# Third buffers for decode's keys and values, page numbers in registers, and an early first pair of heads

### What does this kernel compute?

```python
# one request group; for decode k, v, cum begin with the 512 past rows
k_past = cache_k[page_table].reshape(8, 512, 16, 64)      # likewise v_past, lf_past
cum = cumsum(concatenate([lf_past, lf_new], axis=1), axis=1)
q = (hn @ fa_wq).reshape(bsz, t, 16, 64)
s = einsum('bqhd,bkhd->bhqk', q, k) / 8 + cq[..., None] - ck   # cq, ck: cum at query, key
p = softmax(where(k_pos <= q_pos, s, -inf))
out = einsum('bhqk,bkhd->bqhd', p, v).reshape(bsz, t, 1024) @ fa_wo
x = x + (1 + g1) * out                                    # then the FFN and the last norm
```

### Which lines change?

Keys and values of a request get three buffers each; two of the key buffers lie over X, so X returns after the last request's scores and not near the end of the attention, and the third value buffer takes the place of the second key buffer. A buffer is loaded when the request three before has used it. The page numbers are read from the table once, while the attention runs, and stay in registers of SyncE. The keys and values of the first pair of heads are loaded during the query projection, and that pair's queries as soon as their part of q_split is written; VectorE writes the constant rows of that pair's buffers inside the projection and those of the other two sets behind the first head's softmax. The first scores wait for the two PSUM slots and not for the end of the query stores. In the attention, the two weighings that belonged to two steps are done together at every second step. Some of VectorE's preparation for decode moves from the last heads to the second. The list of semaphores, which gains kb_in2 and vb_in2, is left out below.

```diff
@@ -289,7 +289,7 @@
     a = Area(O_HN + KT * TB, O_R3)
-    VB = [a(f"VB{e}", [P, NPG, D]) for e in range(2)]
+    VB = [a(f"VB{n}", [P, NPG, D]) for n in range(2)]
     OS = a("OS", [P, 2 * P])
...
@@ -298,8 +298,10 @@
     VST = w2("VST", [P, KT, TS])
+    x = Area(O_X, O_HN)
+    KB = [KB0] + [x(f"KB{n}", [P, NPG, KT, PAGE]) for n in (1, 2)]
     b = Area(O_R3 + KT * TB, O_W)
-    KB = [KB0, b("KB1", [P, NPG, KT, PAGE])]
+    VB.append(b("VB2", [P, NPG, D]))
     VN = b("VN", [TS, D])
...
@@ -394,53 +396,68 @@
+        pages = []
+
         def past_logs(k):
-            for g in range(NPG):
-                page = sp.value_load(I["page_table"][0:1, k * NPG + g:k * NPG + g + 1], min_val=0,
-                                     max_val=I["cache_k"].shape[0] - 1)
+            pages.append([sp.value_load(I["page_table"][0:1, k * NPG + g:k * NPG + g + 1], min_val=0,
+                                        max_val=I["cache_k"].shape[0] - 1) for g in range(NPG)])
+            for g, page in enumerate(pages[k]):
                 sp.dma_start(LFP[16 * k:16 * k + 16, g * PAGE:(g + 1) * PAGE],
-        sp.wait_ge(S["const_rows"], 1)
-        sp.wait_ge(S["x_kept"], 16)
-        for n in range(2):
-            sp.wait_ge(S[f"v_out{n}"], KT // 2 * 16 + 16)
-            sp.wait_ge(S[f"split_out{n}"], KT * 64 + 64)
-        sp.wait_ge(S["q_ready"], 2)
-        sp.dma_start(MKS[:], I["mask_new"]).then_inc(S["sconst"], 16)
-
-        def pages(k):
-
-            return [sp.value_load(I["page_table"][0:1, k * NPG + g:k * NPG + g + 1], min_val=0,
-                                  max_val=I["cache_k"].shape[0] - 1) for g in range(NPG)]
-
-        def keys(k):
-            for g, page in enumerate(pages(k)):
-                sp.dma_start(KB[k % 2][:, g, :, :], I["cache_k"][page]).then_inc(S[f"kb_in{k % 2}"], 16)
-
-        def values(k):
-            for g, page in enumerate(pages(k)):
-                sp.dma_start(VB[k % 2][:, g, :], I["cache_v"][page]).then_inc(S[f"vb_in{k % 2}"], 16)
-
-        def head_in(h):
+        def key_parts(h):
             n = h % 4
-            if h > 3:
-                sp.wait_ge(S["s_ready"], 16 * (h // 2 - 1))
-            for t, rows, src in ((Q1, 0, QSC[h, 0]), (K1, 0, KSC[h, 0]), (Q1, HD, QSC[h, 0]), (K1, HD, KSC[h, 1]),
-                                 (Q2, 0, QSC[h, 1]), (K2, 0, KSC[h, 0])):
+            for t, rows, src in ((K1, 0, KSC[h, 0]), (K1, HD, KSC[h, 1]), (K2, 0, KSC[h, 0])):
                 sp.dma_start(t[n][rows:rows + HD, :].bitcast(F32), src).then_inc(S[f"kq_in{n}"], 16)
             sp.dma_start(Q2[n][HD + 2:LOGS, :].bitcast(F32), NCS[h]).then_inc(S[f"kq_in{n}"], 16)
+
+        def query_parts(h):
+            n = h % 4
+            for t, rows, src in ((Q1, 0, QSC[h, 0]), (Q1, HD, QSC[h, 0]), (Q2, 0, QSC[h, 1])):
+                sp.dma_start(t[n][rows:rows + HD, :].bitcast(F32), src).then_inc(S[f"kq_in{n}"], 16)
+        sp.wait_ge(S["x_kept"], 16)
+        sp.wait_ge(S["const_rows"], 1)
+        for n in range(2):
+            sp.wait_ge(S[f"v_out{n}"], KT // 2 * 16 + 16)
+            sp.wait_ge(S[f"split_out{n}"], KT // 2 * 64 + 64)
+        for h in range(2):
+            key_parts(h)
+        values_in(0)
+        sp.wait_ge(S["split_out0"], (KT // 2 + 1) * 64 + 64)
+        for h in range(2):
+            query_parts(h)
+        sp.wait_ge(S["q_ready"], 2)
+        for n in range(2):
+            sp.wait_ge(S[f"split_out{n}"], KT * 64 + 64)
+        sp.wait_ge(S["const_rows"], 2)
+        sp.dma_start(MKS[:], I["mask_new"]).then_inc(S["sconst"], 16)
+
+        def keys(k):
+            for g, page in enumerate(pages[k]):
+                sp.dma_start(KB[k % 3][:, g, :, :], I["cache_k"][page]).then_inc(S[f"kb_in{k % 3}"], 16)
+
+        def values(k):
+            for g, page in enumerate(pages[k]):
+                sp.dma_start(VB[k % 3][:, g, :], I["cache_v"][page]).then_inc(S[f"vb_in{k % 3}"], 16)
+
+        def head_in(h):
+            if h > 3:
+                sp.wait_ge(S["s_ready"], 16 * (h // 2 - 1))
+            query_parts(h)
+            key_parts(h)
+
         for pair in range(KT):
-            head_in(2 * pair)
-            head_in(2 * pair + 1)
-            values_in(pair)
+            if pair:
+                head_in(2 * pair)
+                head_in(2 * pair + 1)
+                values_in(pair)
             if pair > 1:
...
@@ -449,21 +466,23 @@
         sp.wait_ge(S["s_ready"], 16 * (KT - 1))
-        sp.dma_start(X[:], XSC).then_inc(S["x_again"], 16)
-
-
+        keys(1)
+        keys(2)
         sp.wait_ge(S["s_ready"], 16 * KT)
         sp.wait_ge(S["weighed"], STEP0[GROUPS])
-        keys(1)
-        for k in range(2, NB):
-            sp.wait_ge(S["sc_psum"], k - 1)
+        values(2)
+        for k in range(3, NB):
+            sp.wait_ge(S["sc_psum"], k - 2)
             keys(k)
-            sp.wait_ge(S["sc_o"], k - 1)
+            sp.wait_ge(S["sc_o"], k - 2)
             values(k)
         sp.wait_ge(S["sc_psum"], NB)
-        weights(UNITS_1, UNITS_2, False)
+        for u in range(2):
+            sp.dma_start(WRAW[:, u, :], I["wstream"][UNITS_1 + u]).then_inc(S[f"w_raw{u}"], 16)
+        sp.dma_start(X[:], XSC).then_inc(S["x_again"], 16)
+        weights(UNITS_1 + 2, UNITS_2 - 2, False)
...
@@ -747,7 +766,7 @@
             e = k % 2
-            pe.wait_ge(S[f"kb_in{e}"], 64 * (k // 2 + 1))
+            pe.wait_ge(S[f"kb_in{k % 3}"], 64 * (k // 3 + 1))
             pe.wait_ge(S["qx_ready"], k + 1)
...
@@ -755,7 +774,7 @@
                         pe.matmul(PS[rows, o + g * PAGE:o + (g + 2) * PAGE], QX[e][:, 32 * p:32 * p + 32],
-                                  KB[e][:, g:g + 2, p, :], start=(f == 0), stop=False, skip_group_check=True)
+                                  KB[k % 3][:, g:g + 2, p, :], start=(f == 0), stop=False, skip_group_check=True)
                 for j in range(4):
...
@@ -781,12 +800,12 @@
             pe.wait_ge(S["sc_pt"], k + 1)
-            pe.wait_ge(S[f"vb_in{k % 2}"], 64 * (k // 2 + 1))
+            pe.wait_ge(S[f"vb_in{k % 3}"], 64 * (k // 3 + 1))
             for g in range(NPG + 1):
                     if g < NPG:
-                        mm = pe.matmul(PS[rows, 3072:3328], PTS[:, g, rows], heads(VB[k % 2][:, g, :], j), start=(g == 0),
+                        mm = pe.matmul(PS[rows, 3072:3328], PTS[:, g, rows], heads(VB[k % 3][:, g, :], j), start=(g == 0),
                                        stop=False, skip_group_check=True)
...
@@ -802,7 +821,8 @@
-        pe.wait_ge(S["q_ready"], 2)
+        for u in range(2):
+            pe.wait_ge(free[u].sem, free[u].now() + 1)
         for a in range(4):
...
@@ -812,10 +832,12 @@
                     scores(g + 1, a, e)
-                if i < 2 and g:
-                    weigh(g - 1, STEPS[(g - 1) % 2] - 2 + i)
-                if i > 1:
-                    weigh(g, i - 2)
+                if i == 1 and g:
+                    for x in (2, 1):
+                        weigh(g - 1, STEPS[(g - 1) % 2] - x)
+                if i > 1 and i % 2:
+                    for x in (3, 2):
+                        weigh(g, i - x)
                 if g == GROUPS - 1 and i == 1:
...
@@ -1117,6 +1139,8 @@
             act.wait_ge(S["weighed"], STEP0[g + 1])
+            if g == 0:
+                act.wait_ge(S["const_rows"], 2)
             for n in range(2):
...
@@ -1556,21 +1580,21 @@
         norm(3, sums=False)
-        with rounds(dve, KT // 2, {ready[0]: 1, ready[1]: 1, k_hi: 4}):
+        def rows_of_ones(sets):
+
+            rows = slice(HD, LOGS)
+            for s in sets:
+                for x, c in ((K2[s], -1.0), (Q2[s], 1.0)):
+                    ins = TSC(x[rows, :], ONES[rows, 0:1].broadcast_to([LOGS - HD, SEQ]), c, None, ALU.mult)
+            ins.then_inc(S["const_rows"], 1)
+
+        for s in range(2):
+            queries_low(s)
+        dve.wait_ge(S["x_kept"], 16)
+        rows_of_ones((0, 1))
+        with rounds(dve, KT // 2 - 1, {ready[0]: 1, ready[1]: 1, k_hi: 4}):
             for s in range(2):
                 queries_low(s)
-
-
-        dve.wait_ge(S["q_ready"], 2)
-        for n in range(2):
-            dve.wait_ge(S[f"split_out{n}"], KT * 64 + 64)
-        chain(dve.memset(OF[:, :, SEQ:S0], 0.0))
-        dve.wait_ge(S["x_kept"], 16)
-        rows = slice(HD, LOGS)
-        for s in range(4):
-            for x, c in ((K2[s], -1.0), (Q2[s], 1.0)):
-                ins = TSC(x[rows, :], ONES[rows, 0:1].broadcast_to([LOGS - HD, SEQ]), c, None, ALU.mult)
-        ins.then_inc(S["const_rows"], 1)
...
@@ -1602,6 +1626,11 @@
             inverse(0, 3, e)
+        dve.wait_ge(S["q_ready"], 2)
+        for n in range(2):
+            dve.wait_ge(S[f"split_out{n}"], KT * 64 + 64)
+        dve.memset(OF[:, :, SEQ:S0], 0.0)
+        rows_of_ones((2, 3))
         def queries(k):
...
@@ -1619,8 +1648,6 @@
             chain(dve.tensor_copy(req(CUMS[:, PAST:KEYS]), CN[:].unsqueeze(1).broadcast_to([P, NB, TD])))
```

(20 more changed lines are left out.)

### What does the profiler show before the change?

The page is one execution under the profiler, slowest core; times in us unless marked ns, Lnnn a source line. Parts: engine busy times, 40 slices in busy tenths (PEclk is TensorE's granted clock), DMA queues, the critical chain, the costliest instruction groups (busy, mean ns, idle before and its releaser), DMA issues.

```text
span 3616.7 us, 49888 instructions
## 1 busy us (share of the span) xinstructions
PE 3219.7 (89%) x18800; PEld 2873.3 (79%) x18800; DVE 1408.1 (39%) x2101; ACT 949.2 (26%) x1531; POOL 1117.7 (31%) x571
## 2 busy tenths in 40 slices
PE   8999998969999999986997688853869999999985
PEld 2249795959999999985997666631769999999985
DVE  2322727254444343445103155521244344343444
ACT  1112616044122122123113154421134122131222
POOL 0013131623333333332332154411423333333331
PEclk9999999989999999998999899976989999999997
DMA  8661112211111111110443553534211111111111
GB/s 299 235 208 42 40 46 76 65 40 41 47 41 46 41 46 41 46 35 28 158 142 135 132 114 91 156 140 169 87 30 46 42 46 42 45 42 45 42 45 55
DMA packets 77048, 295.30 MB, mean 82 GB/s; under 512 B 13104, under 2 KB 14512, under 8 KB 69536
## 3 DMA queue, kind: packets, MB, share of 16 engines
q1 hardware_dynamic: 63216, 244.51, 21.9%
q10 hardware_dynamic: 13744, 49.61, 4.0%
HBM read 253.98 MB, written 40.10 MB: 81 GB/s over the span
## 4 chain that ended last, share of the span: by engine, by line
PE 66%; DVE 6%; issue 5%; SPq 4%; ACT 2%; DMA 2%; POOL 0%; DVEq 0%; ACTq 0%; POOLq 0%
PE PS L545 58%; SPq L414 3%; PE PS L743 2%; PE PS L726 2%; PE PS L710 1%; DVE TN L1244 1%; DVE HL L1253 1%; PE PS L711 1%; ACT PX L1113 1%; DMA KB<-in_cache_k 1%; PE PS L571 0%; DMA X<-in_xT 0%; DVE ACC L1221 0%; PE PS L757 0%; SPq L419 0%
## 5 line engine op out<-in xcount | busy, mean ns | idle before, releaser
L483 POOL TENSOR_TENSOR WH<-WRAW,ZERO 128x1024 fp32r<-128x1024 f32 x214 | 408.3, 1908 | 2057.6 <-ACTq L872 1214.8
L545 PE MATMUL PS<-HH,WH 128*128 128x342 f32 (+1 forms) x3384 | 757.2, 332 | 101.7 <-DVE HL L1253 94.0
L545 PE MATMUL PS<-HL,WH 128*128 128x342 f32 (+1 forms) x3384 | 755.0, 331 | 0.0
L545 PE MATMUL PS<-HH,WL 128*128 128x342 f32 (+1 forms) x3384 | 751.5, 330 | 0.0
L545 PEld LDWEIGHTS PS<-HH,WH 128*128 128x128 f32 x3384 | 600.7, 190 | 116.2 <-issue 68.2
L545 PEld LDWEIGHTS PS<-HL,WH 128*128 128x128 f32 x3384 | 605.9, 190 | 0.2
L545 PEld LDWEIGHTS PS<-HH,WL 128*128 128x128 f32 x3384 | 604.1, 190 | 1.9
L486 POOL TENSOR_TENSOR WL<-WRAW,WH 128x1024 fp32r<-128x1024 f32 x214 | 545.9, 2551 | 16.8
L1470 DVE SCALAR_TENSOR_TENSOR FC<-FU,FCW,FC 128x1026 f32<-128x1026 f32 x96 | 242.4, 2525 | 593.3 <-ACT FC L976 593.3
L545 PE MATMUL PS<-AH,WH 128*128 128x342 f32 (+1 forms) x1152 | 257.9, 332 | 23.3 <-DVE AL L1488 23.3
L545 PE MATMUL PS<-AL,WH 128*128 128x342 f32 (+1 forms) x1152 | 256.2, 331 | 0.0
(11 more groups left out here) (261 smaller groups left out, 3595.0 us busy)
## 6 DMA issues: line engine op xcount, KB each, us to landing
WRAW<-in_wstream SPq DMA_DIRECT2D x214, 512.0 KB, 3.6
MWA<-in_mod_w SPq DMA_DIRECT2D x28, 1024.0 KB, 4.9
MWB<-in_mod_w SPq DMA_DIRECT2D x28, 1024.0 KB, 4.9
KB<-in_cache_k SPq DMA_DIRECT2D x32, 512.0 KB, 5.1
VB<-in_cache_v SPq DMA_DIRECT2D x32, 512.0 KB, 4.8
Q<-q_split SPq DMA_DIRECT2D x48, 256.0 KB
K<-k_split SPq DMA_DIRECT2D x48, 256.0 KB
out_kv<-STG ACTq DMA_DIRECT2D x16, 545.0 KB, 2.9
```

Source lines behind the costliest of these rows:

```text
L483: pool.tensor_tensor(WH[:, u, :], WRAW[:, u, :], ZERO[:].broadcast_to([P, UNIT]), ALU.add).then_inc(hi.sem, 1)
L545: mm = pe.matmul(PS[:, o:o + hi - lo], lhs(n), rhs[:, k, lo:hi], start=first and n == 0 and m == 0, stop=last and n == len(kts) - 1 and m ...
```

### How fast was the old version?

| | |
|---|---|
| time, median of 3 runs (lowest, highest) | 3617.52 us (3615.71, 3619.7) |
| the profiled execution: own time, span | 3618.12 us, 3616.7 us |
| TensorE busy in the span; granted clock, mean share of full | 89%; 0.95 |
| TensorE busy, 2050 to 2100 us (start of attention); clock | 23.29 of 50 us; 0.57 |
| TensorE busy, 2150 to 2200 us (amid attention); clock | 44.44 of 50 us; 1.00 |
| TensorE busy, 2450 to 2500 us (amid decode); clock | 17.69 of 50 us; 0.66 |
| highest DMA rate in a slice of 6.25 us, 2330 to 2580 us | 412 GB/s |

### What was expected?

TensorE waits in two stretches, the hand-over to the attention and decode, where its own 10.1 us or the transfers' 11 us per request then bound. Sum: 3617.5 - 26 - 78 = 3513 us, range 3490 to 3535.

### Did it help?

Faster: a run takes 3.9% less time than it did.

The kernel takes 3478.54 us (3475.87 to 3481.11) where it took 3618.61 us: a ratio of 0.9611, 95% interval 0.9595 to 0.9628, 140 us less. The spans of the two profiled executions differ by 137.0 us (3616.7 and 3479.7). Five landmarks divide the way there into four stretches. The first is the last low half of the queries, at 2045.50 us before and at 2046.63 after. The next three are ScalarE's taking of a group's output (OF). The attention does not go head by head, as the text ahead has it: each of its 16 groups works on two heads, a pair, with half of their query tiles, so that two groups make a pair of heads. The last landmark is the first matmul of the output projection.

What follows compares the result with a forecast made beforehand.

Steps and rivals of the forecast that it cites:

- main cause: Decode: SyncE reads each page number from memory again before keys and before values; one request's scores start 24.22 us after the last's.
- decode: Eight decode requests: registers and three buffers leave about 7 of 84.5 us of TensorE's waits for keys, gain 78 us.
- weighing in pairs: Attention's steps: weighing two tiles at every second step was taken as 0, within 8 us.
- the hand-over from the query projection to the attention: Last low half of queries to first score: 29.6 us shrinks to about 1, some 3 return; gain about 26 us.
- TensorE's own work and handshakes in decode: Each decode request: 24.22 us period with 14.1 us waiting for keys, so about 10.1 us, which becomes the bound unless transfers do.
- 11 us for the transfers: Each decode request: 4.2 MB takes 10.2 us at 412 GB/s, the highest rate of a slice; estimated 11 us at a sustained rate.
- some 3 us that were forecast: Start of the attention: some 3 us return where VectorE writes the other constant rows behind the first softmax.
- the one way to a slower kernel: Attention: paired weighing delays copies of turned weights over 1 us in 112 steps, costs some 112 us, time 3625; slower 0.03.
- X's return behind decode: Residual stream's return moves behind decode, beside the first output projection; no wait of that projection expected.

### Why the time fell by 140 us and not by the 104 that were forecast

The forecast was 3513 us, from 3490 to 3535; the kernel took 3478.5. Its direction and its main cause were right, and the time fell below its range. Of the terms of its sum, decode gained 98.0 us and not 78, weighing in pairs 12.5 us and not 0, and the hand-over from the query projection to the attention 20.0 us and not 26; another 7.7 us came from the last three groups of the attention (a group is half of the query tiles of a pair of heads), for which it had no term. The step that failed by most is the one that took TensorE's own work and handshakes in decode as fixed at 10.1 us per request: with the waits gone they took 7.1 us.

**The main cause: SyncE read each page number from memory twice more in decode.** Decode, from the last group's output to the first matmul of the output projection, fell from 173.4 to 75.4 us, 98.0 of the 137 us by which the profiled spans differ. With page numbers in registers alone, two buffers kept, it took 87.8 us (85.6 less), and the kernel 3541.4 us where the kernel before took 3621.6 beside it. With the page numbers read again in the kernel after, third buffers kept, decode took 150.2 us, 74.8 more than in the kernel after. So the registers are worth 74.8 to 85.6 of the 98.0 us. The rest, from 87.8 to 75.4 us, came with the third buffers; but these two kernels differ in the attention too, and the third buffers were not added alone to the registers. Before, SyncE's instructions for page numbers were these (min, median, max ns; first and last start in us):

```profile
L414 SPq TENSOR_LOAD <-in_page_table_ptr x64: 813/825/4544, 2275.7 to 2538.9; - x64
L414 SPq TENSOR_LOAD <-in_page_table x64: 452/458/797, 2278.1 to 2539.8; - x64
```

The two loads of one number have medians of 0.825 and 0.458 us, and the first behind a group of issues takes up to 4.5 us; four numbers and four issues took some 12 us, and a request needs that for keys and again for values: 24 us, the pace that the kernel before had. The Trainium skill (DMA: Bandwidth & Descriptors, "Latency and other measured facts") gives a floor of about 600 ns for such a load. The 0.458 us here lies below that, and the 4.5 us far above; here the measured times decide.

**The step that failed: TensorE's own time per request was taken as fixed.** The forecast took 10.1 us per request for TensorE's work and handshakes, set 11 us for the transfers against it, and so left 7 of the 84.5 us of waits for keys: a gain of 78 us. The first scores of the second and of the eighth request, before and then after:

```profile
2401.74 1.94 PE L757 MATMUL PS<-KB,QX 128*32 128x256 f32 x16 [8.02 <-issue]
...
2537.26 1.94 PE L757 MATMUL PS<-KB,QX 128*32 128x256 f32 x16 [15.39 <-DMA KB<-in_cache_k]
```
```profile
2353.39 1.07 PE L776 MATMUL PS<-KB,QX 128*32 128x256 f32 x16
...
2400.14 1.76 PE L776 MATMUL PS<-KB,QX 128*32 128x256 f32 x16 [4.37 <-DMA KB<-in_cache_k]
```

These six steps took 135.5 us before and 46.8 after. The waits for keys in them fell from 84.5 to 8.1 us, 76.4 us less. The rest of the time fell from 51.0 to 38.6 us, another 12.4 us that the forecast did not have. Its 10.1 us were one period of 24.22 us less the mean of six waits; over all six steps the rest was 8.5 us each. And they were read at a low clock. The windows amid decode (length; busy us of PE, PEld, DVE, ACT, POOL; granted clock, DMA share, GB/s), before and after:

```profile
2384.00:2556.00 172.00, 66.05 (x824) 32.73 (x824) 27.15 (x95) 31.26 (x81) 22.75 (x10) 0.70 0.48 177
```
```profile
2345.00:2385.00 40.00, 33.06 (x545) 17.74 (x545) 18.34 (x65) 18.40 (x47) 9.53 (x4) 0.96 1.01 401
2385.00:2405.00 20.00, 12.04 (x188) 6.29 (x185) 3.47 (x12) 5.47 (x13) 4.69 (x2) 0.91 0.87 355
```

TensorE was busy for 66 of 172 us before, at a granted clock of 0.70, and for 33 of 40 us after, at 0.96 (means of the two levels of 1.2 and 2.4 GHz; 1.00 is the upper one). So a matmul of queries with cached keys (min, median, max ns) went from 634 to 379 ns:

```profile
L757 PE MATMUL PS<-KB,QX x256: 379/634/636, 2371.5 to 2540.5; 128*32 128x256 f32 x128
```
```profile
L776 PE MATMUL PS<-KB,QX x256: 378/379/634, 2331.8 to 2403.2; 128*32 128x256 f32 x128
```

With the page reads put back into the kernel after, the clock between the same two scores was 0.70, and the rest of the time 46.2 us instead of 38.6. So 7.6 of the 12.4 us go with the reads; for the others the runs show no single cause.

That the waits fell by nearly the 78 us that were forecast is luck, as the forecast had the transfers set a pace of 11 us from the start. In the kernel after, keys of three requests and values of two had been asked for before the attention ended. So the second and the third of the six steps took 7.1 us without a wait for keys, and only the last three requests waited for them, 0.8, 3.0 and 4.4 us. With registers but two buffers, the last five steps did take 11.35 us on average. The transfers of the kernel after ran at 401 GB/s meanwhile. The Trainium skill (HBM Reference, "Specifications (TRN2)") says that a core streaming alone gets about 425 GB/s. The trace, with its 401, comes near to that.

**One wait was left out.** Between the last output of the attention and the second request's scores 9.2 us were saved, from 18.7 to 9.5; TensorE's wait of 8.0 us there was not in the forecast's sum. It too goes back to the reads. Before, SyncE read the four page numbers for these keys only behind the attention, from 2384.12 us on, and asked for the keys at 2394.00. With the numbers in registers alone the stretch took 10.6 us, though the keys were still asked for behind the attention. With the keys asked for ahead, but the numbers read again, it took 9.6 us. So either change alone is enough. The 9.2 us and the 76.4 and 12.4 above add up to decode's 98.0.

**The hand-over to the attention gave 20 us, not 26.** The forecast read the first score at 2075.13 us, 29.6 us after the last low half of the queries. That was the second head's. The first head's scores had started at 2067.43, 21.9 us after it, as the timeline of the kernel before shows:

```profile
2067.43 0.77 PE L710 MATMUL PS<-K,Q 128*128 128x512 f32 x1 [24.07 <-DMA Q<-logs]
...
2075.13 0.79 PE L710 MATMUL PS<-K,Q 128*128 128x512 f32 x1 [5.52 <-DMA Q<-logs]
```

So 7.7 us of the gap had already been in use. The first score now starts 0.6 us after the last low half, which gains 21.3 us. From it to the first group's output 48.6 us pass instead of 47.3, so only 1.3 of the some 3 us that were forecast return, although the constant rows that moved behind the first softmax took 5.1 us on VectorE (2063.18 to 2068.29) and TensorE waited 2.84 us for a copy behind them. No run undid the early loads alone. But from the last low half to the first group's output it took 71.3 us with registers alone, and 47.9 and 48.7 us in the two runs that kept the early loads.

**Weighing in pairs is a gain, not a nought, and not the risk that it was named as.** The forecast held 0 within 8 us, and saw in it the one way to a slower kernel. With single weighings put back, the twelve groups in the middle took 12.7 us more and the kernel 10 to 13, and a pair of heads 35.95 us instead of 34.17 at the same clock. TensorE's weighing matmuls kept it busy for 9.4 instead of 11.3 us per pair of heads, while the mean length of one hardly changed (320 and 326 ns). A pair of heads has 7 runs of weighings between turnings where it had 14; by the 1.78 us saved, an estimate is 0.25 us for each run less. Why a run costs that, the measurements don't show.

**The last three groups gained 7.7 us, which the forecast didn't have at all.** It is not the weighing: with single weighings they took 42.2 us, where the kernel after took 43.1. Most of it, 5.1 us, lies in the second of the three stretches between outputs. There VectorE's preparation for decode had stood, which moved to the second group of the attention. In both kernels with it in the old place, the one before and the one with registers alone, this stretch took 23.8 and 23.6 us at a granted clock of 0.86; in the three with it moved it took 18.8 to 18.9 us at 1.00. Over the last three groups of the kernel before, TensorE waited for VectorE's copies of turned weights:

```profile
PE PS L726 <- DVE PT L1595: 4.2, 2, 2.4
```

With single weighings in the kernel after that wait was 0.6 us. The move was not tried alone, so that it is the cause is not shown. The first of the three stretches took 19.4 us at 0.82 before and 16.3 at 0.90 after; with registers alone it took 15.9 at 1.00.

**X's return behind decode cost nothing that the trace shows,** as was forecast: from the start of the last request's scores to the first matmul of the projection 19.1 us passed before and 19.2 after, and the rest took 1060.3 and 1060.4 us.

### What carries over to other kernels?

When a queue issues loads by a table, count what the queue itself does for each load: a third buffer can't hide an issuer that is busy all the time, and a number that is used twice is better read once, early, in a stretch where the queue idles. An estimate of an engine's own time per round must be read at the clock that it will have once the waits are gone, and prefetched rounds don't pay the transfers' price. In this attention it paid to keep a run of equal matmuls together, and their inputs had buffers enough for it.

### What did the runs show of the hardware that was not expected?

A VectorE write of four constant rows, 4 x 1024 elements, started every 0.60 us in the kernel before, where GpSimd was idle. In the kernel after, where GpSimd normalised weights beside it (eight operations, 10.66 us from 2058.20), the four took 5.1 us. The first two writes before, and GpSimd's row after:

```profile
2052.02 0.68 DVE L1572 TENSOR_SCALAR K<-ONES 4x1024 fp32r<-4x1024 f32 x1
2052.63 0.68 DVE L1572 TENSOR_SCALAR Q<-ONES 4x1024 fp32r<-4x1024 f32 x1
```
```profile
2058.20 10.66 POOL L526 TENSOR_TENSOR PX<-PX,RIN 128x1024 f32<-128x1024 f32 x8 [33.31 <-DVE RIN L1611]
```

The four rows for the first pair's buffers, which the kernel after writes inside the projection, went the same way: the first, begun at 1974.99 us while GpSimd split weights (until 1976.75), took 2.30 us, and the three behind it 0.68 us each. That GpSimd is the cause was not tested by taking its work away.

In the kernel before with registers alone, all six pairs of heads amid the attention ran at a granted clock of 0.95 and took 37.0 to 37.6 us, where the kernel before took 36.0 at 1.00 in four of them, 36.5 at 1.00 in one and 37.2 at 0.95 in one. What in the order of the work decides that is open.
